# Bias rows of the condition products: one row on the first partition, added in the first multiply-add

### What does this kernel compute?

```python
c_act = jax.nn.silu(c)                                  # 1 x 1024
mod = c_act @ w_ada[l] + b_ada[l]                       # 1 x 6144
sh1, sc1, gt1, sh2, sc2, gt2 = jnp.split(mod, N_ADA, axis=-1)
...
h = h + gt1[:, None, :] * (merged @ w_out[l])
...
h = h + gt2[:, None, :] * hierarchical_moe(...)
...
fmod = c_act @ w_ada_final + b_ada_final                # 1 x 2048
shf, scf = jnp.split(fmod, 2, axis=-1)
return modulate(rmsnorm(h, g_norm_final), shf, scf)
```

### What does the change do?

The broadcast load to 128 partitions becomes a load of one row to the first partition, after GpSimd has set the region to zero on all partitions. The first product of blocks 8 to 15 becomes a multiply-add that takes this region as its addend; the sum over partitions then holds the bias, and the result is copied instead of added.

```diff
@@ class Gp(Line)
+    def fill(self, out, v, sem=None):
+        self.in_turn()
+        self.tell(self.e.memset(out, v), sem)
@@ ada_dve
                 v.wait_ge(f"ld_ada{k // 4}", 16 * (j + 1))
-                if k == 0:
+                if k == 0 and j >= FF_CHUNKS:
+                    v.wait_ge("ld_rows", 16)
+                    v.stt(ada_acc, src, cact[:, 0:1], ada_rows[:, j - FF_CHUNKS, :], ALU.mult, ALU.add)
+                elif k == 0:
                     v.ts(ada_acc, src, cact[:, 0:1], None, ALU.mult)
@@ ada_rows_dve
                 v.wait_ge("ada_spread", j + 1)
-                v.wait_ge("ld_rows", 16)
-                v.tt(row, PS[:, 7, :], row, ALU.add, sem="rows_added")
+                v.copy(row, PS[:, 7, :], sem="rows_added")
@@ ff_act
-                a.wait_ge("br_sum", 4 * DEPTH)
-                a.e.dma_start(Gf[:, 0:4 * D], rows2[0:1, 0:4 * D].broadcast_to([P, 4 * D])).then_inc(sems["ld_rows"], 16)
+                a.wait_ge("rows_zeroed", 1)
+                a.e.dma_start(Gf[0:1, 0:4 * D], rows2[0:1, 0:4 * D]).then_inc(sems["ld_rows"], 16)
@@ layer_pool
+            if l + 1 == DEPTH:
+                g.wait_ge("br_sum", 4 * DEPTH)
+                g.fill(Gf[:, 0:4 * D], 0.0, sem="rows_zeroed")
             norm_pool(g, 2 * l + 1)
             ff_pool(g, l)
```

More of the change, by code:

```diff
@@ L109 @@
 lat_var lat_rs lat_normed ang_set ang_sin lat_turned lat_hi lat_lo mla_rot mla_turned mla_t0 mla_t1
-rows_added
+rows_zeroed rows_added
 route_sub route_exp
```

### What does the profiler show before the change?

The page is one execution under the profiler, slowest core; times in us unless marked ns, Lnnn a source line. Parts: engine busy times, 40 slices in busy tenths (PEclk is TensorE's granted clock), DMA queues, the critical chain, the costliest instruction groups (busy, mean ns, idle before and its releaser), DMA issues.

```text
span 1636.5 us, 19946 instructions
## 1 busy us (share of the span) xinstructions
PE 1535.0 (94%) x7240; PEld 1239.0 (76%) x7240; DVE 1177.8 (72%) x1528; ACT 874.8 (53%) x1129; POOL 135.2 (8%) x133
## 2 busy tenths in 40 slices
PE   7999999999998999999989999799977999999995
PEld 5787778888886787777868777678766888777774
DVE  5787677676776787676767777665556555899985
ACT  5644665544444644576444443446533445777872
POOL 0470000000000363000000000000000000000000
PEclk9999999999999999999999999899987999999998
DMA  7534334477666444333576766443205455899991
GB/s 298 180 129 155 129 132 152 171 281 282 251 240 237 160 155 154 130 131 127 180 282 246 267 234 247 152 155 107 100 13 206 160 184 186 305 350 345 347 363 47
DMA packets 45440, 326.06 MB, mean 199 GB/s; under 512 B 5280, under 2 KB 5280, under 8 KB 6688
## 3 DMA queue, kind: packets, MB, share of 16 engines
q1 hardware_dynamic: 38304, 278.94, 47.3%
q0 software_dynamic: 4608, 33.56, 5.3%
q10 hardware_dynamic: 2432, 12.30, 2.0%
HBM read 323.73 MB, written 1.05 MB: 198 GB/s over the span
## 4 chain that ended last, share of the span: by engine, by line
PE 49%; issue 30%; DVE 12%; ACT 6%; DMA 2%; POOL 0%; ACTq 0%; DVEq 0%; POOLq 0%
PE PS L147 47%; DVE PR L179 4%; DVE w_lo L168 2%; PE PS L152 2%; ACT w_hi L161 2%; DMA PR<-wada 2%; ACT S L161 1%; DVE PR L168 1%; ACT L161 1%; DVE S L168 1%; DVE h_lo L168 1%; DVE at_lo L168 1%; ACT PR L161 0%; ACT a_hi L161 0%; DVE S L179 0%
## 5 line engine op out<-in xcount | busy, mean ns | idle before, releaser
L168 DVE TENSOR_TENSOR w_lo<-stage,w_hi 128x1024 fp32r<-128x1024 f32 x532 | 659.2, 1249 | 310.9 <-ACT w_hi L161 305.8
L161 ACT ACTIVATE w_hi<-stage 128x1024 fp32r<-128x1024 f32 x532 | 559.9, 1058 | 556.9 <-PE PS L147 551.7
L147 PE MATMUL PS<-w_hi,a_hi 128*128 128x512 f32 x1088 | 437.1, 402 | 14.8 <-DVE w_lo L168 7.5
L147 PE MATMUL PS<-w_lo,a_hi 128*128 128x512 f32 x1088 | 425.4, 391 | 0.0
L147 PE MATMUL PS<-w_hi,a_lo 128*128 128x512 f32 x1088 | 425.2, 391 | 0.0
L147 PEld LDWEIGHTS PS<-w_hi,a_hi 128*128 128x128 f32 x1088 | 204.8, 188 | 66.1 <-issue 10.4
L147 PEld LDWEIGHTS PS<-w_hi,a_lo 128*128 128x128 f32 x1088 | 204.8, 188 | 44.3
L147 PEld LDWEIGHTS PS<-w_lo,a_hi 128*128 128x128 f32 x1088 | 205.1, 188 | 40.5 <-issue 1.0
L147 PE MATMUL PS<-w_hi,h_hi 128*128 128x512 f32 (+1 forms) x352 | 141.8, 403 | 6.6 <-issue 4.5
L147 PE MATMUL PS<-w_lo,h_hi 128*128 128x512 f32 (+1 forms) x352 | 138.5, 393 | 0.0
L147 PE MATMUL PS<-w_hi,h_lo 128*128 128x512 f32 (+1 forms) x352 | 137.9, 392 | 0.0
(11 more groups left out here) (240 smaller groups left out, 1645.3 us busy)
## 6 DMA issues: line engine op xcount, KB each, us to landing
stage<-wall SPq DMA_DIRECT2D x170, 1024.0 KB, 4.9
stage<-wexp SPq DMA_DIRECT2D x96, 1024.0 KB, 6.0
PR<-wada POOLq DMA_DIRECT2D x32, 1024.0 KB, 10.0
G<-gate_b ACTq DMA_DIRECT2D x2, 1536.0 KB, 8.6
G<-rows ACTq DMA_DIRECT2D x1, 2048.0 KB, 11.8
lsm<-small ACTq DMA_DIRECT2D x3, 563.0 KB, 3.6
X<-x_in ACTq DMA_DIRECT2D x1, 1024.0 KB, 5.0
PR<-rows ACTq DMA_DIRECT2D x1, 1024.0 KB, 4.9
```

The lines of the kernel that those rows point to most:

```text
L147: ins = self.e.matmul(out, lhsT, rhs, start=start, stop=stop, skip_group_check=True)
L161: self.tell(self.e.activation(out, in_, func, **kw), sem, chain)
L168: self.tell(self.e.tensor_tensor(out, a, b, op), sem, chain)
```

### What were the times without the change?

| | |
|---|---|
| time, median of 3 runs | 1640.75 us (1639.04 to 1642.54) |
| profiled execution, own time | 1638.27 us |
| its span | 1636.5 us |
| mean granted TensorE clock | 0.98 |
| PE (TensorE) busy | 1535.0 us, 94% |
| DVE (VectorE) busy | 1177.8 us, 72% |
| ACT (ScalarE) busy | 874.8 us, 53% |
| POOL (GpSimd) busy | 135.2 us, 8% |
| load of the bias rows, 2048 KB, issued at 824.42 | 11.8 us to landing |
| `wada` loads issued in 308 to 342 us (first layer), median | 7.4 us to landing |
| `wada` loads issued in 815 to 850 us (second layer), median | 13.7 us to landing |
| span's slices 832 to 840 us, all DMA | busy 0.99, 418 GB/s |

### Faster or slower?

The edit hardly moved the run time (-0.21%).

The changed kernel takes 1636.15 us in the median of 20 runs (1633.24 to 1639.93); the kernel before, in 20 runs beside them, 1639.65 us (1634.43 to 1643.37). The ratio is 0.9979, with a 95% interval from 0.9970 to 0.9988: 3.4 us faster, between 2.0 and 4.9. The forecast was 1635.4 us from a base of 1640.75 us, 5.3 us faster.

What follows compares the result with a forecast made beforehand. The 2 MB bias load was taken to delay condition weights, stalling VectorE and then TensorE, with all later work hanging on that block. 1640.75 - 5.7 for the load + 0.4 for added work = 1635.4 us, range 1633.0 to 1638.8.

Steps and rivals of the forecast that it cites:

- The stall would go: Second layer's feed-forward: without the 2 MB load, VectorE's 4.56 us idle for condition weights and TensorE's 3.47 us wait end.
- The cost of the longer first operations: First operation of eight blocks grows from 0.48 to 0.75 us; about 0.02 us of each seen, 0.4 us allowed in all.
- The zero fill: GpSimd's fill runs during the output projection, tens of us before ScalarE asks for it; included in the 0.4 us allowance.
- The 1 us that was to stay: Second layer's norm: about 1 us of the layers' 6.71 us difference comes from two more ScalarE DMA issues and stays.
- 5.7 us for what goes with the load: Second layer, norm's last low halves to next block's first product: the rest of the 6.71 us difference goes, about 5.7 us.
- the gain is over 0.2%: Whole kernel: faster by over 0.2%, given a chance of 0.74.

### Why was the prediction right, and where its size was off?

**The main cause.** The kernel became 3.4 us faster (ratio 0.9979, 0.9970 to 0.9988) because the 2 MB broadcast of the biases no longer competes with the loads of the first condition block of the second layer. In the profile before, VectorE idled 4.56 us for these weights; the low halves that TensorE needs come behind them in VectorE's order of work, so TensorE waited 3.47 us, and it then ran at half clock for some microseconds. On one chip the kernel before took 1639.09 us and the changed one 1636.29 us. With nothing but the load cut to one row it took 1635.53 us (ratio 0.9981, 0.9969 to 0.9993). With the full broadcast kept but issued 25 us earlier it took 1635.4 us (0.9974, 0.9960 to 0.9987). With the broadcast put back into the changed kernel it took 1639.68 us (1.0010, 0.9998 to 1.0023). The form of the sum and the smaller load are thus not needed for the gain; the load's moment is what mattered.

**The stall would go: right.** It was forecast that the weights would land earlier and that TensorE's gap would vanish. Their loads took 13.7 us before and 7.9 us after, the first product waits for nothing, and the gap is gone in all four profiles of kernels without the late broadcast, and there, at 3.5 to 4.4 us, in all four with it.

**The cost of the longer first operations: right in size.** The forecast was about 0.02 us of 0.27 us where VectorE has idle time behind them, and 0.4 us in all. The trace shows 0.32 us over seven of the eight blocks between the changed kernel and the one with the row load alone, and 0.26 us of it at a single block, in which small operations for the rotation angles had used up the idle time. At the eighth block VectorE waited 0.5 us for weights behind the longer operation, which can hide it. The Trainium skill ("VectorE: DVE Perf Modes", the perf-mode tier table) has an fp32 multiplication by a column, with one source tensor in SBUF, run at twice the rate of an elementwise operation of two tensors. The trace agrees in direction, with 0.48 us for the multiplication and 0.75 us for the multiply-add of two tensors, both of 512 columns.

**The zero fill: right.** It took 3.52 us during the output projection, 25 us before anyone needed it.

**The 1 us that was to stay: right.** The forecast left 1 us of the difference between the layers to two more load issues of ScalarE. From the last low halves of the norm to the first product of the next condition block the changed kernel took 38.30 us in the second layer, 1.13 us more than the 37.17 us of the first layer. With the broadcast issued earlier, and so one of the two issues out of the way, it took 37.74 us.

**The mis-sized step: 5.7 us for what goes with the load.** It was the second layer's 43.88 us for that interval less the first layer's 37.17 us, less 1 us, from one profile. The whole kernel gained 3.4 us; with the 0.4 us of cost, the runs leave 3.8 us for this term. The first pair of profiles seems to bear the 5.7 out, with 43.88 us before and 38.30 us after. But some 2 us of this difference were low clock behind the gap of 3.47 us, and low clock comes and goes between executions. Three profiles of the kernel before had 43.88, 44.89 and 42.87 us, so the first was not an unlucky one. The changed kernel had 38.30 us in one profile and 39.95 us in the other: there the clock was at 0.66 from 830 to 835 us, behind a wait of 1.89 us that the kernel before has too, at 1.69 us. So the step took for granted that the second layer would then run as cleanly as the first, and it did not always. By the averages of these profiles the interval gained 4.75 us. Over the whole stretch, from the last low halves of the norm to the first sum into `X` behind all eight blocks, it was 203.70, 204.12 and 201.78 us before, 203.20 us on average, and 198.15 and 199.73 us after, 198.94 us on average: 4.3 us, not 5.55 us. The Trainium skill ("TensorE: Matmul & The Clock Gate", Part 1) says of a kernel's first matmuls that the number of them that run at the lower clock varies between runs of one and the same kernel. The traces show such a variation in mid-kernel: from 510 to 515 us the granted clock was 0.50 in one profile of the changed kernel and 1.00 in the other.

**What was luck.** The forecast time, 1635.4 us, is 0.75 us off, the forecast gain, 5.3 us, is 1.9 us off and lies outside the measured interval of 2.0 to 4.9 us. The difference is the base: it was 1640.75 us in 3 runs and 1639.65 us in 20. The forecast that the gain is over 0.2% came true narrowly, with 0.21% and an interval from 0.12 to 0.30%.

**What stays open.** The 4.3 us of the few profiles and the 3.4 us of the 20 runs are not told apart, as the latter's interval goes from 2.0 to 4.9 us. It would take many more profiles to say how much low clock either kernel has in this stretch on average.

### What carries over to other kernels?

A load's price depends on what is awaited while it moves. A bulk load of something needed much later should be issued in a stretch where TensorE has its operands in hand, even if the DMA engines are nearly full there: with 2 MB moved 25 us earlier and nothing else changed, this kernel gained 4.3 us, about 0.5 us of it because ScalarE no longer issued the load just ahead of work that TensorE waits for. Where two layers run the same code, the difference of the same interval in both finds such a stall and sizes it, but the part of it that is low clock should be counted at less than one profile shows.

### What was not expected of the hardware?

- The low clock shows behind short waits, and not each time. TensorE waits 2.24 to 2.47 us for the last condition block of the first layer at about 507 us in all eight profiles; six of them have a granted clock under 0.95 in 505 to 515 us, the other two stay at 1.00. In one case it cost about 2.6 us, where the whole change brought 3.4 us. In the low stretch the matmuls of 512 columns start 0.43 us apart, outside it 0.23 us, which are the two levels of 1.2 and 2.4 GHz.
- A profile's span says little about a difference of 3 us. Three profiles of the same kernel had spans of 1636.5, 1643.6 and 1637.2 us.
- The weights of the second layer's last condition block came late for VectorE in six of eight profiles, by 0.20 to 1.07 us, whether or not the broadcast ran beside block 8.
- The zero fill of 128 x 4096 elements took GpSimd 3.52 us, and the copy that replaced the addition of a tensor read from PSUM took VectorE the same 0.68 to 0.69 us.
